# Two modulation chunks issued from ScalarE, chunk 3 in halves, the last expert's down chunks in quarters, two idle products in the routing

## The chip, the cores and the metric

One core of a Trainium2 chip runs the kernel. The metric is the device time of one execution in microseconds (us), taken as the median of several executions. The engines are TensorE (PE; PEld is its weight load), VectorE (DVE), ScalarE (ACT), GpSimd (POOL) and SyncE (SP); SPq is SyncE's instruction queue, from which every transfer of the kernel before is issued.

## The reference

One inference step of a two-layer backbone over 128 context tokens and 256 sample tokens, with a width of 1024, all in float32. What matters here is the start of a layer, its routing and its experts:

```
for l in range(2):                       # both token groups, same weights
    sh1, sc1, g1, sh2, sc2, g2 = split(silu(cond) @ w_ada[l] + b_ada[l])    # 1024 -> 6 * 1024
    h = rms_norm(x, norm1_g[l]) * (1 + sc1) + sh1
    z = h @ w_in[l]                      # then four token mixers, gates, w_branch, w_out
    x = x + g1 * mix
    h = rms_norm(x, norm2_g[l]) * (1 + sc2) + sh2
    aff = softmax(h @ w_router[l])       # 16 experts, each takes its top tokens
    for e in range(16):                  # 16 tokens of the context, 32 of the sample
        y = (silu(xs @ w_gate[l, e]) * (xs @ w_up[l, e])) @ w_down[l, e] * g
    x = x + g2 * scatter_add(y)
y = rms_norm(x, final_norm_g)
```

## The kernel before

The kernel is one program, written by hand for each engine, with semaphores between the engines. Each engine runs its part of the opening and then, for each of the two layers, the mixer and the experts.

**The opening** computes the modulation from `w_ada`, which is stored in twelve chunks of 512 columns (2048 KB each, 16 KB in each of 128 partitions). The first half of the shift and the scale come from chunks 0 and 2 (`opening_pe`), the second halves from chunks 1 and 3 (`ada_main` and `ada_mod` in `mixer_tensor`). The start of the first layer is `first_sync` on SP (all loads), `first_tensor` on PE (a small transposition of the conditioning, 9 idle products whose output nobody reads, then `opening_pe`), `first_scalar` on ACT (silu of the conditioning, the sums of squares of the three row tiles of X, the copies of the two chunk results out of PSUM, the scaling of the third row tile) and `first_vector` on DVE. The results of chunks 0 and 2 are copied by ACT and laid across partitions by PE (L707). Then DVE makes the gain of the norm (L727), and ACT and DVE modulate the first four column blocks of the transposed rows (L692, L695), while PE multiplies chunk 1, then chunk 3. The first tile of the input projection (L1034) needs the gains of chunk 3 as well. Of `w0`, the first chunk of `w_in`, the two halves are loaded right behind chunk 3.

**The mixer** is a long run of products on PE (L1034) with weights that ACT and POOL or DVE split in two parts.

**The routing** is the end of the mixer and the start of the experts. After the last router products (L1257) PE runs 3 idle products (L763), and then transposes the affinities (L1838), which DVE has written at L1766.

**The experts** use 96 chunks of 2048 KB in each layer (4 of gate and up, 2 of down for each of the 16 experts). SP issues their loads in a fixed order into nine places that are used in turn, each as soon as the chunk that stood there has been used. PE waits for each chunk in `gate_up` (L1898) and `down` (L1931). A product of a row of a chunk is two products of 512 columns. The chunks of the last expert stand at the end of the order. Number 93 (`LAST_UP`) is loaded in three parts with waits of their own, number 94 is one load with one wait, and number 95 (`LAST_DOWN`) is loaded as four quarters (L602) with a wait for each. In the first layer the parameters and chunks 0, 2, 1, 3 of the second layer's `w_ada` and the halves of its `w0` are issued behind them. After the last expert PE runs 2 idle products and combines the outputs (L1950); at the end of layer 2 the final norm follows.

Of the kernel before, what the change touches and what calls it, by code (L numbers as in the profile page):

```python
# [29 lines left out]
D = 1024  # L30
# [8 lines left out]
NE, FF = 16, 1024  # L39
# [101 lines left out]
def build(nc, A):  # L141
    ctx = ExitStack()
    with ctx:
# [5 lines left out]
        def sem(name):  # L149
# [5 lines left out]
                ("x_in", "const_in", "prm_in", "ada_in0", "ada_in1", "ada_in2", "ada_in3", "cond_in", "cond_t", "cond_zero", "cond_ready",  # L155
# [177 lines left out]
        down_land = [sem(f"down_land{r}") for r in range(4)]  # L333
# [153 lines left out]
        def layer(l):  # L487
# [85 lines left out]
            LAST_UP, LAST_DOWN = NE * PER - 3, NE * PER - 1  # L573
# [20 lines left out]
            def fetch(sp, x, src):  # L594
# [5 lines left out]
                if x == LAST_DOWN:  # L600
                    for r in range(4):
                        sp.dma_start(chunk_row(x, r), src[:, r * D:(r + 1) * D]).then_inc(down_land[r], 16)  # L602
                    return
# [39 lines left out]
            def chunk_landed(pe, x):  # L643

                if x == ONCE:
                    pe.wait_ge(once_land, 32 * (l + 1))
                    return
                if x in HALVED:
                    pe.wait_ge(half_land[x - RING - 1], 16 * (l + 1))
                at = turn(x) % RING  # L650
                a_layer = len([n for n in range(at, NE * PER - 1, RING) if n not in (turn(LAST_UP), turn(LAST_DOWN))])
                pe.wait_ge(e_land[at], (32 if PLACE[at] == LOW else 16) * (l * a_layer + turn(x) // RING + 1))
# [112 lines left out]
            def ada_products(ps, w):  # L765

                for k2 in range(2):
                    for j in range(4):
# [4 lines left out]
            def ada_main(pe, l, c):  # L773
# [3 lines left out]
                if c < 4:  # L777
                    pe.wait_ge(once[f"ada_in{c}"], l * 16 + 16)
                else:
                    landed(pe, name)  # L780
                close_tile(ada_products(ps, slot(name, CH)), name)
# [14 lines left out]
            def load_ada(eng, layer, c):  # L796

                eng.dma_start(ring[:, unit_at[f"ada{c}"][0], :], w_unit(layer, f"ada{c}")).then_inc(once[f"ada_in{c}"], 16)
# [21 lines left out]
            def first_sync(sp):  # L820
# [5 lines left out]
                for c in (0, 2):  # L826
                    load_ada(sp, 0, c)
# [19 lines left out]
            def first_scalar(act):  # L847
                act.wait_ge(once["cond_zero"], 2)
# [139 lines left out]
            def mixer_tensor(pe):  # L988
# [317 lines left out]
                idle_products(T.at["wo2_1"][0], 3)  # L1306
# [524 lines left out]
            def experts_tensor(pe):  # L1831
# [20 lines left out]
                for g in range(NE // GRP):  # L1852
# [55 lines left out]
                    def down(j):  # L1908
# [13 lines left out]
                        for k in range(KT):  # L1922
# [3 lines left out]
                            if x == LAST_DOWN:  # L1926
                                pe.wait_ge(down_land[k % 4], l * 16 + 16)
# [304 lines left out]
```

## Time and profile before

| | |
|---|---|
| median of 3 runs | 1655.64 us (1653.22 to 1657.33) |
| the profiled execution's own time | 1654.25 us |
| its span | 1652.1 us |
| PE busy | 1558.3 us (94%) |
| DVE, ACT, POOL busy | 525.9, 489.5, 353.2 us |
| bytes read from HBM | 533.05 MB, a mean of 324 GB/s with the written ones |

The profile is one execution. Its span is 2.15 us shorter than the time measured for that execution, and that time lies 1.39 us under the median of the runs. A busy PE in this table is not a PE at its peak, so the rows of single stretches say more than the 94%. All line numbers are those of the kernel before.

### The profile page before, as it was taken

What the parts mean: (1) busy time and instruction counts of PE and PEld (TensorE: products, weight loads), DVE (VectorE), ACT (ScalarE), POOL (GpSimd) and SP (SyncE); (2) the same over time, 40 slices, a digit from 0 to 9 for tenths busy, and PEclk for the clock granted to TensorE, in tenths of its full rate; (3) what the DMA queues carried; (4) which work ended last, traced back from release to release, by engine and by line L of the source; (5) the groups of instructions that cost most, each with busy time, mean ns of one, the idle gap of its engine ahead of it and who ended that gap; (6) DMA issues with size and microseconds to landing.
All of it is one profiled execution on the core that took longest, in us unless ns stands there. A gap on an engine that the chain in (4) does not pass through costs nothing.

```text
span 1652.1 us, 20149 instructions
## 1 busy us (share of the span) xinstructions
PE 1558.3 (94%) x8371; PEld 981.3 (59%) x8371; DVE 525.9 (32%) x865; ACT 489.5 (30%) x908; POOL 353.2 (21%) x196
## 2 busy tenths in 40 slices
PE   7999999999999998798899999999999999988986
PEld 4998898984444343243379988899744443423422
DVE  3644443633121121121148244446411212112013
ACT  4445444433111120121153545434321211211202
POOL 1654445720000000000035635468000000000000
PEclk9999999999999999999999999999999999999999
DMA  9734454379999999999994433635799999999995
GB/s 381 250 153 140 176 204 173 133 311 402 426 427 429 426 427 426 427 428 426 417 394 162 168 140 153 240 124 229 317 413 423 427 426 428 426 426 427 429 425 233
DMA packets 54546, 536.72 MB, mean 325 GB/s; under 512 B 13856, under 2 KB 14264, under 8 KB 21944
## 3 DMA queue, kind: packets, MB, share of 16 engines
q1 hardware_dynamic: 54456, 535.43, 78.8%
q8 instruction: 67, 1.10, 0.3%
q14 instruction: 23, 0.19, 0.0%
HBM read 533.05 MB, written 2.36 MB: 324 GB/s over the span
## 4 chain that ended last, share of the span: by engine, by line
PE 68%; DMA 26%; DVE 2%; ACT 1%; POOL 1%; issue 1%; SPq 1%; DVEq 0%; ACTq 0%
PE psum L1034 22%; PE psum L1898 16%; DMA ring<-in_w_e_down 9%; PE psum L1931 8%; DMA ring<-in_w_e_gu 6%; DMA arena<-in_w_e_down 5%; PE psum L1298 4%; PE psum L1230 3%; DMA ring<-in_w_ada 3%; PE psum L1858 3%; PE psum L1950 2%; DMA C<-in_w_e_down 2%; PE psum L769 2%; DMA ring<-in_w_in 1%; PE psum L763 1%
## 5 line engine op out<-in xcount | busy, mean ns | idle before, releaser
L1034 PE MATMUL psum<-HTH,WSR 128*128 128x384 f32 x1536 | 414.1, 342 | 2.1 <-ACT arena L692 1.6
L1898 PE MATMUL psum<-ring,arena 128*64 128x512 f32 x1504 | 340.7, 596 | 29.6 <-DMA ring<-in_w_e_gu 27.7
L1034 PEld LDWEIGHTS psum<-HTH,WSR 128*128 128x128 f32 x1536 | 280.8, 188 | 16.8 <-issue 12.8
L966 POOL TENSOR_TENSOR WSR<-ring,WSR 128x1024 fp32r<-128x1024 f32 x92 | 220.2, 2394 | 261.3 <-ACT WSR L1317 261.3
L1034 PE MATMUL psum<-HTL,WSR 128*128 128x384 f32 x768 | 259.6, 338 | 0.0
L1898 PEld LDWEIGHTS psum<-ring,arena 128*64 128x64 f32 x1504 | 113.3, 137 | 223.4 <-issue 179.8
L1931 PE MATMUL psum<-ring,arena 128*64 128x512 f32 x832 | 187.2, 595 | 12.1 <-DMA ring<-in_w_e_down 10.3
L1317 ACT ACTIVATE WSR<-ring 128x1024 fp32r<-128x1024 f32 x96 | 101.7, 1059 | 302.8 <-PE psum L1034 299.0
L2094 DVE TENSOR_TENSOR arena<-arena,psum 64x512 f32<-64x512 f32 x64 | 44.2, 690 | 410.2 <-PE psum L1898 223.5
L1034 PEld LDWEIGHTS psum<-HTL,WSR 128*128 128x128 f32 x768 | 144.9, 189 | 0.1
L1931 PEld LDWEIGHTS psum<-ring,arena 128*64 128x64 f32 x832 | 66.3, 137 | 111.2 <-issue 110.7
L1898 PE MATMUL psum<-arena 128*64 128x512 f32 x472 | 120.6, 596 | 6.6 <-DMA arena<-in_w_e_gu 6.0
L2077 DVE TENSOR_TENSOR arena<-psum,GROW 32x512 f32<-32x512 f32 x64 | 43.8, 684 | 231.3 <-PE psum L1931 230.7
L1993 ACT ACTIVATE arena<-psum 32x512 f32<-32x512 f32 x64 | 37.7, 589 | 260.8 <-PE psum L1931 260.3
L1988 ACT ACTIVATE arena<-psum 64x512 f32<-64x512 f32 x64 | 37.6, 588 | 254.7 <-PE psum L1898 254.6
L937 POOL MEMSET arena<- 128x888 f32 x2 | 2.1, 1040 | 502.6 <-PE psum L769 502.6
L692 ACT ACTIVATE arena<-psum,MOD,SC 128x128 f32<-128x128 f32 (+1 forms) x144 | 57.1, 460 | 133.5 <-PE psum L1858 128.1
L1898 PEld LDWEIGHTS psum<-arena 128*64 128x64 f32 x472 | 38.5, 137 | 73.3 <-issue 62.1
L1633 DVE TENSOR_TENSOR arena<-arena 128x384 f32<-128x384 f32 x48 | 78.7, 1640 | 1.7
L1858 PEld LDWEIGHTS psum<-arena,XN 128*128 128x128 f32 x384 | 46.9, 191 | 37.4 <-issue 37.4
L1630 DVE TENSOR_TENSOR arena<-arena,psum 128x384 f32<-128x384 f32 x48 | 26.6, 554 | 120.0 <-ACT arena L1432 106.4
L1566 DVE SCALAR_TENSOR_TENSOR psum<-arena,PRM,psum 128x414 f32<-128x414 f32 x116 | 64.7, 657 | 0.0
(230 smaller groups left out, 1736.3 us busy)
## 6 DMA issues: line engine op xcount, KB each, us to landing
ring<-in_w_e_gu SPq DMA_DIRECT2D x92, 2048.0 KB, 30.3
ring<-in_w_e_down SPq DMA_DIRECT2D x48, 2048.0 KB, 31.0
ring<-in_w_ada SPq DMA_DIRECT2D x24, 2048.0 KB, 12.6
ring<-in_w_in SPq DMA_DIRECT2D x22, 2048.0 KB, 9.0
arena<-in_w_e_gu SPq DMA_DIRECT2D x18, 2048.0 KB, 32.3
arena<-in_w_e_gu SPq DMA_DIRECT2D x12, 1536.0 KB, 25.0
arena<-in_w_e_down SPq DMA_DIRECT2D x6, 1536.0 KB, 28.2
ring<-in_w_branch SPq DMA_DIRECT2D x4, 2048.0 KB, 8.5
```

The source lines that it names most:

```text
L692: return nc.scalar.activation(dst, src, ACT.Identity, scale=SC[:, which, k, i:i + 1], bias=MOD[:, sec * KT + k, i:i + 1])
L966: nc.gpsimd.tensor_tensor(WSR[:, 1, i % 2], part_src(i), WSR[:, 0, i % 2].bitcast(F32), ALU.subtract).then_inc(S["w_rest"], 1)
L1034: ins = nc.tensor.matmul(ps[:, 0:TOK], WSR[:, w, i % 2, k, :], x[:, k, :], start=(k == 0 and w == 0 and x is HTH), stop=(k == KT - 1 and w ...
L1230: ins = nc.tensor.matmul(ps[:, 0:TOK], w[:, idx % 2, c, :], x[:, c, :], start=(ins is None), stop=(c == 1 and w is BWL))
L1298: ins = nc.tensor.matmul(ps[:, :], x[:, k, t, :], w[half][:, k, :], start=(k == 0 and turn == 0), stop=(k == KT - 1 and turn == 2))
L1317: nc.scalar.activation(WSR[:, 0, i % 2], part_src(i), ACT.Copy).then_inc(S["w_high"], 1)
L1566: ins = nc.vector.scalar_tensor_tensor(acc if k < CONV_K - 1 else ACC[:, c, :], U[:, c, k:k + AW], w, acc, ALU.mult, ALU.add)
L1633: nc.vector.tensor_tensor(MRG[:, k, :], MRG[:, k, :], GP[:, idx % 2, :], ALU.add).then_inc(S["gate_add"], 1)
L1858: ins = nc.tensor.matmul(ps[:, c0:c0 + P], XN[:, t, k * P:(k + 1) * P], SEL[:, AT_PLACE[t]].rearrange("p e s -> p (e s)"), start=(t != 2), ...
L1898: ins = nc.tensor.matmul(pb[half][64 * m:64 * m + 64, :], XE[:, k, j, :], w[:, half * CH:(half + 1) * CH], start=(k == 0), stop=(k == KT - 1))
L1931: ins = nc.tensor.matmul(ps[64 * half:64 * half + 64, :], XE[:, k, j, :], chunk_row(x, k % 4)[:, half * CH:(half + 1) * CH], start=(k == 0 ...
L2094: e_release(nc.vector.tensor_tensor(AA[0:64, cols], TMP[64:128, cols], ps[64:128, :], ALU.mult), f"gu{j}_{half}")
```

## The change

It has four parts. ScalarE's queue issues the loads of chunks 0 and 2 of the first layer's `w_ada`, ahead of its first computation; SP no longer issues them. Chunk 3 of `w_ada` is loaded as two halves in both layers, and its products wait for the first half ahead of the first four and for the second half ahead of the last four. Chunk 94 of each layer's experts, the first down chunk of the last expert, is loaded as four quarters with a wait for each, as chunk 95 is already. The routing runs 2 idle products, not 3.

```
-                for c in (0, 2):
-                    load_ada(sp, 0, c)
                 load_parameters(sp, 0)
                 for c in (1, 3):
                     load_ada(sp, 0, c)
...
             def first_scalar(act):
+                for c in (0, 2):
+                    load_ada(act, 0, c)
                 act.wait_ge(once["cond_zero"], 2)
...
             def load_ada(eng, layer, c):
-                eng.dma_start(ring[:, unit_at[f"ada{c}"][0], :], w_unit(layer, f"ada{c}")).then_inc(once[f"ada_in{c}"], 16)
+                at, image = unit_at[f"ada{c}"][0], w_unit(layer, f"ada{c}")
+                if c == 3:
+                    eng.dma_start(ring[:, at, 0:2 * D], image[:, 0:2 * D]).then_inc(once["ada_in3"], 16)
+                    eng.dma_start(ring[:, at, 2 * D:4 * D], image[:, 2 * D:4 * D]).then_inc(once["ada_in3b"], 16)
+                else:
+                    eng.dma_start(ring[:, at, :], image).then_inc(once[f"ada_in{c}"], 16)
...
-            def ada_products(ps, w):
+            def ada_products(ps, w, second=None):
                 for k2 in range(2):
+                    if k2 and second:
+                        second()
                     for j in range(4):
...
-            LAST_UP, LAST_DOWN = NE * PER - 3, NE * PER - 1
+            LAST_UP, LAST_DOWNS = NE * PER - 3, (NE * PER - 2, NE * PER - 1)
...
-                if x == LAST_DOWN:
+                if x in LAST_DOWNS:
                     for r in range(4):
-                        sp.dma_start(chunk_row(x, r), src[:, r * D:(r + 1) * D]).then_inc(down_land[r], 16)
+                        sp.dma_start(chunk_row(x, r), src[:, r * D:(r + 1) * D]).then_inc(down_land[x - LAST_DOWNS[0]][r], 16)
...
-                            if x == LAST_DOWN:
-                                pe.wait_ge(down_land[k % 4], l * 16 + 16)
+                            if x in LAST_DOWNS:
+                                pe.wait_ge(down_land[x - LAST_DOWNS[0]][k % 4], l * 16 + 16)
...
-                idle_products(T.at["wo2_1"][0], 3)
+                idle_products(T.at["wo2_1"][0], 2)
```

The first place is the start of the program on ScalarE. Before, its first instruction is the table load for the silu:

```order
L2156 UNCONDITIONAL_BRANCH [waits barrier_Pool_Activation_PE_DVE_SP_release]
L850 ACT_TABLE_LOAD [waits cond_t]
L850 ACTIVATE condT<-psum 128x8x2 [waits cond_zero]
L735 ACTIVATE XN,SS<-X 128x1024 [waits x_in]
L737 ACT_TABLE_LOAD
```

Now two loads of 2048 KB stand ahead of it, and they wait for nothing:

```order
L2167 UNCONDITIONAL_BRANCH [waits barrier_Pool_Activation_PE_DVE_SP_release]
L809 DMA ring<-in_w_ada 128x4096 x2
L861 ACT_TABLE_LOAD [waits cond_t]
L861 ACTIVATE condT<-psum 128x8x2 [waits cond_zero]
L735 ACTIVATE XN,SS<-X 128x1024 [waits x_in]
```

The two loads have moved from SP, where they stood sixth and seventh, behind the constants and X. The second place is that start on SP, before:

```order
L823 DMA C<-in_const 128x384
L824 DMA X<-in_x_prompt 128x1024
L825 DMA X<-in_x_sample 128x2x1024
L798 DMA ring<-in_w_ada 128x4096 x2
L818 DMA arena<-in_b_ada 48x128
```

and the same start now, up to the halves of `w0`:

```order
L834 DMA C<-in_const 128x384
L835 DMA X<-in_x_prompt 128x1024
L836 DMA X<-in_x_sample 128x2x1024
L829 DMA arena<-in_b_ada 48x128
L829 DMA arena<-in_norm_g 8x128 x2
L829 DMA arena<-in_conv_w 62x128
L829 DMA arena<-in_conv_b 2x128
L829 DMA arena<-in_conv_ln_g 2x128
L829 DMA arena<-in_conv_ln_b 2x128
L809 DMA ring<-in_w_ada 128x4096
L806 DMA ring<-in_w_ada 128x2048
L807 DMA ring<-in_w_ada 128x2048
```

The parameters follow X at once, then chunk 1 whole and chunk 3 as two loads. The third place is the end of the second layer's experts on PE, where the products of the down chunks 94 and 95 stand (the transpositions of the last expert's activations, L1917, are right ahead of them). Before:

```order
L1917 MATMUL psum<-C,arena 128x64 x3
L1931 MATMUL psum<-arena 64x512 [waits e_land3,e_free6,e_free5]
L1931 MATMUL psum<-arena 64x512 x7
L1931 MATMUL psum<-ring,arena 64x512 [waits down_land0,e_free7]
L1931 MATMUL psum<-ring,arena 64x512
```

and now:

```order
L1928 MATMUL psum<-C,arena 128x64 x3
L1942 MATMUL psum<-arena 64x512 [waits down_land0_0,e_free6,e_free5]
L1942 MATMUL psum<-arena 64x512
L1942 MATMUL psum<-arena 64x512 [waits down_land0_1]
L1942 MATMUL psum<-arena 64x512
L1942 MATMUL psum<-arena 64x512 [waits down_land0_2]
L1942 MATMUL psum<-arena 64x512
L1942 MATMUL psum<-arena 64x512 [waits down_land0_3]
L1942 MATMUL psum<-arena 64x512
L1942 MATMUL psum<-ring,arena 64x512 [waits down_land1_0,e_free7]
```

The one wait for the whole of chunk 94 has become four, each ahead of two products.

## Rows read from the trace of the kernel before

**Rows 1.** The page, part 2: busy tenths of the transfer engines in 40 equal slices

```profile
DMA  9734454379999999999994433635799999999995
```

**Rows 2.** Windows: length, busy us of five engines, granted clock, DMA share, GB/s

```profile
2.00:4.00 2.00, 0.00 (x0) 0.00 (x0) 0.00 (x0) 0.00 (x0) 0.00 (x0) 1.00 0.72 217
4.00:6.00 2.00, 0.26 (x1) 0.18 (x1) 0.00 (x0) 1.47 (x2) 0.00 (x0) 1.00 0.96 248
20.00:30.00 10.00, 9.03 (x72) 5.32 (x72) 4.39 (x12) 4.88 (x9) 2.08 (x2) 1.00 1.00 420
...
365.00:370.00 5.00, 5.00 (x33) 4.48 (x32) 1.01 (x3) 1.98 (x5) 0.00 (x0) 1.00 0.00 0
...
375.00:390.00 15.00, 13.15 (x67) 6.21 (x67) 10.33 (x29) 5.33 (x13) 0.00 (x0) 1.00 1.00 426
...
550.00:806.00 256.00, 228.26 (x1082) 90.52 (x1080) 41.30 (x65) 38.07 (x79) 0.00 (x0) 1.00 1.01 427
812.00:817.00 5.00, 3.88 (x24) 2.16 (x26) 1.11 (x2) 0.38 (x1) 0.00 (x0) 1.00 1.05 401
817.00:842.00 25.00, 24.02 (x146) 11.20 (x143) 14.03 (x28) 12.30 (x23) 3.40 (x3) 1.00 1.01 420
```

**Rows 3.** Timeline of the opening: start, us, instruction, idle before it and releaser

```profile
2.88 0.94 SPq L798 DMA_DIRECT2D ring<-in_w_ada  x2
...
4.13 0.26 PE L842 MATMUL psum<-C,XN 16*128 16x16 f32 x1 [4.13 <-DMA C<-in_const]
...
6.01 8.11 PE L763 MATMUL psum<-C 128*128 128x384 f32 x18 [1.62 <-ACT condT L850]
...
10.71 1.06 ACT L735 ACTIVATE XN<-X 128x1024 f32<-128x1024 f32 x1 [4.75 <-DMA X<-in_x_sample]
...
15.63 1.92 PE L769 MATMUL psum<-ring,condT 128*32 128x512 f32 x16 [1.51 <-DMA ring<-in_w_ada]
...
17.48 2.20 PE L763 MATMUL psum<-C 128*128 128x384 f32 x6
...
20.96 1.92 PE L769 MATMUL psum<-ring,condT 128*32 128x512 f32 x16 [1.27 <-DMA ring<-in_w_ada]
...
26.18 0.91 ACT L692 ACTIVATE arena<-psum,MOD,SC 128x128 f32<-128x128 f32 x2 [1.59 <-DVE SC L727]
...
29.64 1.02 PE L994 MATMUL psum<-C,arena 128*128 128x2 f32 x8
...
30.86 1.92 PE L769 MATMUL psum<-ring,condT 128*32 128x512 f32 x16 [0.20 <-DMA ring<-in_w_ada]
...
33.34 1.05 ACT L1317 ACTIVATE WSR<-ring 128x1024 fp32r<-128x1024 f32 x1
...
34.94 1.22 DVE L1520 TENSOR_TENSOR WSR<-ring,WSR 128x1024 fp32r<-128x1024 f32 x1
```

**Rows 4.** Timeline around the routing of layer 1

```profile
374.11 2.18 PE L763 MATMUL psum<-C 128*128 128x384 f32 x6
...
375.87 0.21 DVE L1766 TENSOR_TENSOR arena<-arena 128x48 f32<-128x48 f32 x1
...
376.23 0.38 PE L1838 MATMUL psum<-C,arena 128*16 128x128 f32 x2
```

**Rows 5.** Timeline around the end of layer 1's experts

```profile
814.29 3.65 PE L1931 MATMUL psum<-arena 128*64 128x512 f32 x16 [0.79 <-DMA arena<-in_w_e_down]
...
842.27 1.06 ACT L1317 ACTIVATE WSR<-ring 128x1024 fp32r<-128x1024 f32 x1 [3.73 <-DMA ring<-in_w_in]
```

**Rows 6.** Timeline around the end of layer 2's experts

```profile
1626.62 0.35 PE L1917 MATMUL psum<-C,arena 64*128 64x64 f32 x3
...
1627.77 5.35 PE L1931 MATMUL psum<-arena 128*64 128x512 f32 x16 [0.80 <-DMA arena<-in_w_e_down]
```

**Rows 7.** Windows ahead of and over chunk 94's products at the end of layer 2

```profile
1624.60:1628.00 3.40, 1.62 (x14) 1.19 (x14) 1.80 (x3) 0.97 (x2) 0.00 (x0) 1.00 0.98 398
1628.00:1631.50 3.50, 3.50 (x10) 1.19 (x8) 0.00 (x0) 0.00 (x0) 0.00 (x0) 0.51 0.58 233
```

More of the change, by code:

```diff
@@ L154, in build @@
         once = {n: ctx.enter_context(nc.semaphore(n)) for n in
-                ("x_in", "const_in", "prm_in", "ada_in0", "ada_in1", "ada_in2", "ada_in3", "cond_in", "cond_t", "cond_zero", "cond_ready",
+                ("x_in", "const_in", "prm_in", "ada_in0", "ada_in1", "ada_in2", "ada_in3", "ada_in3b", "cond_in", "cond_t", "cond_zero", "cond_ready",
                  "w_in0_0", "w_in0_1", "fin_g_in", "fin_y", "fin_out")}
@@ L332, in build @@
         up_land = [sem(f"up_land{r}") for r in range(2)]
-        down_land = [sem(f"down_land{r}") for r in range(4)]
+        down_land = [[sem(f"down_land{i}_{r}") for r in range(4)] for i in range(2)]
         e_full = [sem(f"e_full{b}") for b in range(8)]
@@ L650, in chunk_landed @@
                 at = turn(x) % RING
-                a_layer = len([n for n in range(at, NE * PER - 1, RING) if n not in (turn(LAST_UP), turn(LAST_DOWN))])
+                a_layer = len([n for n in range(at, NE * PER - 1, RING) if n not in (turn(LAST_UP), *map(turn, LAST_DOWNS))])
                 pe.wait_ge(e_land[at], (32 if PLACE[at] == LOW else 16) * (l * a_layer + turn(x) // RING + 1))
@@ L776, in ada_main @@
                 ps = open_tile(pe, name)
-                if c < 4:
+                second = None
+                if c == 3:
+                    pe.wait_ge(once["ada_in3"], l * 16 + 16)
+                    second = lambda: pe.wait_ge(once["ada_in3b"], l * 16 + 16)
+                elif c < 4:
                     pe.wait_ge(once[f"ada_in{c}"], l * 16 + 16)
@@ L780, in ada_main @@
                     landed(pe, name)
-                close_tile(ada_products(ps, slot(name, CH)), name)
+                close_tile(ada_products(ps, slot(name, CH), second), name)
             def ada_gate(pe, c):
@@ L796, in load_ada @@
             def load_ada(eng, layer, c):
-                eng.dma_start(ring[:, unit_at[f"ada{c}"][0], :], w_unit(layer, f"ada{c}")).then_inc(once[f"ada_in{c}"], 16)
+                at, image = unit_at[f"ada{c}"][0], w_unit(layer, f"ada{c}")
+                if c == 3:
+                    eng.dma_start(ring[:, at, 0:2 * D], image[:, 0:2 * D]).then_inc(once["ada_in3"], 16)
+                    eng.dma_start(ring[:, at, 2 * D:4 * D], image[:, 2 * D:4 * D]).then_inc(once["ada_in3b"], 16)
+                else:
+                    eng.dma_start(ring[:, at, :], image).then_inc(once[f"ada_in{c}"], 16)
             def load_first_weights(eng, layer):
```

## The prediction

> **What bounds the kernel now.** PE is busy for 94% of the span, which says little, so I read the slices first. Their DMA line shows two kinds of stretches: mixers, where the transfers run at three to seven tenths, and experts, where they stand at nine for 200 us on end [rows 1]. The windows tell which of the two limits: between 550 and 806 us the transfers move 427 GB/s at a share of 1.01 while PE idles for 28 of 256 us [rows 2]. There PE waits for chunks, and no saving on PE shortens anything. The stream of expert weights of layer 1 begins after a gap without any traffic (365 to 370 us), is full by 375 us [rows 2], and goes on without a break into the opening of layer 2: the window up to 842 us still shows a share of 1.01 at 420 GB/s [rows 2]. So the time falls in three parts: what lies ahead of an expert stream, the stream itself, which is a matter of bytes and rate, and what comes after it. A shift ahead of the first stream moves everything behind it, since the mixer is PE's and the stream starts where the mixer's end frees places. What PE gains inside a stream is lost to the next wait for a chunk. Only the last stream has nothing to stream behind it, so PE's last products count again.
>
> In the opening, the timeline shows two chains of nearly the same length. One is the transfers: the constants, X and four chunks in one queue, of which chunk 3 is the last, with PE waiting 0.20 us for it at 30.86 us. The other is the arithmetic: constants at 4.13 us, 9 idle products to 14.12, chunk 0's products at 15.63, 3 idle products, chunk 2's products at 20.96 us, gains, ACT's first modulation at 26.18, chunk 1's spreading (L994) done at 30.66 us [rows 3]. The slack between the chains is those 0.20 us.
>
> **The change part by part.**
>
> *Chunks 0 and 2 from ScalarE.* What SP saves is the 0.94 us of issuing two loads [rows 3]. The transfers have unused time at the start: they moved 217 and 248 GB/s in the windows from 2 to 6 us, against 420 from 20 to 30 us [rows 2]. That is 0.93 MB where 1.68 would go, or 1.8 us of stream. A second queue that is full at 2 us can return up to those 1.8 us to chunk 3 and to the halves of w0. But 4.19 MB (10.0 us at 420 GB/s) now compete with the constants and X instead of standing behind them, and the constants gate the idle products, which stand ahead of chunk 0's products on PE whether chunk 0 has landed or not. No row shows two queues at work, so I bound it by how the 16 transfer engines may share:
>
> - Row by row, one from each queue in turn. A row of a chunk is 16 KB, which at 420/16 = 26 GB/s takes 0.62 us; a row of the constants is 1.5 KB, 0.06 us. Each engine has 8 rows of the constants, so they need 8 x 0.68 = 5.4 us in place of 0.5: they land at about 9.0 us instead of 4.1, 4.9 us late. The idle products then end at 14.1 + 4.9 = 19.0 us; from the start of chunk 0's products to the end of the 3 idle ones it is 19.68 - 15.63 = 4.05 us, and so chunk 2's products start at 23.05 us, not 20.96: 2.1 us late [rows 3]. X follows, 24 rows of 4 KB for each engine, of which 8 still take turns with the chunks (8 x 0.78 us) and 16 go alone (16 x 0.16 us): 8.8 us more, so it lands near 18 instead of 10.7 us. ACT's three squares of 1.06 us, each with a root behind it, still end ahead of chunk 2's result.
> - By equal bytes. The constants lose only half a microsecond, but behind X it is chunk 1 on SP's queue that shares with chunk 2. Chunk 2's last byte is then about the 8.1th MB instead of the 6.0th, 5.1 us more of stream, less the 1.8 us returned: 3.3 us late.
>
> Both give a later chunk 2, by 2.1 and 3.3 us, and with it a later gain and chunk 1. After the 0.20 us of slack the products of chunk 3 start 1.9 to 3.1 us later. I take 1.9, since the profile counts the transfers in packets of a row. The lower bound is a sharing that costs nothing (the second rival), -2.3 us.
>
> *Chunk 3 in halves.* The first four products can run while the second half (2.5 us of stream) comes, and 0.96 of the 1.92 us come off the transfer chain [rows 3]. If the arithmetic chain is the late one, as above, both halves lie there already: 0. In layer 2, ACT waits 3.73 us for the first half of w0, until 842.27 us [rows 5], and copies chunk 3's result after that: 0 too.
>
> *Two idle products in the routing.* One of them is 2.18/3 = 0.73 us. The affinities are written at 376.08 us and their transposition starts at 376.23 [rows 4], so 0.15 us could be gained, in front of a stream that has been full since 375 us. PE reaches the wait for chunks before that stream ends, and the 0.15 us go there: 0 in each layer. The cover of the other 0.5 us is the softmax on DVE; a lower clock for the gather would cost PE a few microseconds, which the stream covers in the same way.
>
> *Chunk 94 in quarters.* In layer 1, PE waits 0.79 us for it [rows 5], but what follows is bound by the stream as far as ACT's 3.73 us of waiting, so the earlier start gives nothing. The cost is the stream's: the window in which chunk 95's quarters travel (rows of 4 KB) shows 401 GB/s against 427 with whole chunks [rows 2], so 2.10 MB take 5.2 us instead of 4.9: +0.3 us at the landing of w0 (bounds 0 and 0.5, the latter with chunk 3's halves at the same price). In layer 2, PE is through with its transpositions at 1626.97 us and starts at 1627.77, after 0.80 us of waiting [rows 6]. The first quarters are there by then, so the start moves to within the 0.20 us that PE stood before a chunk just landed [rows 3]: -0.6 us. The last quarter is needed 2.7 us after the start, so chunk 94 has no wait left, and chunk 95 has 3.65 us of cover.
>
> *The clock at the end.* These 16 products take 5.35 us in layer 2 and 3.65 us in layer 1 [rows 5, 6], because the granted clock is 0.51, the lower of its two levels (1.2 GHz), from 1628 to 1631.5 us [rows 7]. PE had been busy for only 1.62 of the 3.4 us just ahead [rows 7]; the same stretch of layer 1 kept the full clock. With 0.6 us less of idling the drop may stay away: 0 to -1.7 us. It came in one of two places, so I count half, -0.85.
>
> Sum against the profiled execution's own time: 1654.25 + 1.9 + 0.3 - 0.6 - 0.85 = 1655.0 us. The median of the runs shown lies 1.4 us above that execution, and they spread over 4.1 us; I leave the sum as it is.
>
> **The rivals.**
>
> - *The opening gets shorter.* If X and the constants are not held up (SP's queue served first, or enough spare in the engines), chunk 2 lands early, the arithmetic chain is freed down to the end of the idle products, 14.12 + 4.05 = 18.2 against 20.96 us, 2.75 us earlier, and the transfers return 1.8 us. The first half of w0 then limits: ACT splits it at 33.34 us and DVE starts at 34.94 [rows 3], so no more than 2.3 us can be had. The low rates before 6 us speak for it; that all transfers run at a share of 1.0 afterwards speaks against it, since what is brought forward pushes something back. With -1.8 the time is 1654.25 - 1.8 - 1.15 = 1651.3 us.
> - *The opening is held up by whole transfers, and the kernel is slower.* If each engine carries out its whole part of a load before it turns to the other queue, the constants come behind 10.0 us of chunks and land near 13.5 us, 9.4 us late. The idle products end at 23.5 us and chunk 2's products start at 27.6, 6.6 us late; with the slack, 1654.25 + 6.4 - 1.15 = 1659.5 us. It decides from a delay of the constants of 2.8 us, where the wait for chunk 2 (1.27 us) and that for chunk 0 (1.51 us) are used up. Nothing in the trace shows such large turns, and nothing excludes them. The Trainium skill, page "DMA: Bandwidth & Descriptors", section "Queues, rings and completion order", says that an engine goes round its queues packet by packet, a packet being typically 9 to 17 descriptors, and 8 rows with their completion would be one such packet: by that rule this rival would be the outcome. No run here shows it yet.
> - *The change does nothing here.* The order at the engines hardly changes and the chains keep their lengths: 1654.25 + 0 - 1.15 = 1653.1 us.
>
> **How the numbers follow.** Forecast 0.45 (opening 1.9 to 3.1 us later), shorter opening 0.33, no effect 0.10, whole transfers 0.12. Each has the clock's 0.85 us to either side, which gives 1654.1 to 1657.1 for the forecast alone. The range is 1650.6 to 1659.6 us, from the shorter opening to the whole transfers. A change of 0.3% is 5.0 us, about what a measurement of this kernel tells from none. Faster than 1650.7 takes the shorter opening at its bound of 2.3 us and the full clock, a fifth to a quarter of that case: 0.07. Slower than 1660.6 takes whole transfers with more delay than computed: 0.07. The rest, 0.86, is no change.
>
> **What would show it.** The start of the 9 idle products (6.01 us before): 10 to 11 if rows take turns, about 6.5 with equal bytes, 15 with whole transfers, unchanged in the shorter opening. ACT's first square (10.71 us): 12 to 18. The products of chunk 3 (30.86 us): near 32.8. The transposition at the routing 0.1 us nearer to the softmax, with no change at 550 us and later. In layer 2's opening, ACT still waiting for w0, 0.3 us further from the stream's start. At the end, chunk 94's products within 0.2 us of the transpositions, at either clock. The prediction is wrong if the opening moves by more than 4 us, or if the stream between 550 and 842 us changes its rate.

## The result and the profile after

The changed kernel, called after from here on, takes 1659.0 us (median of 20 runs, 1655.96 to 1663.17) against 1656.14 us for the kernel before (20 runs, 1652.84 to 1661.65). The ratio is 1.0017, with a 95% interval of 1.0009 to 1.0024: 2.8 us slower (1.5 to 4.0). That is within the 0.3% that the prediction called no change, but it is a loss that these runs resolve. The forecast of 1655.0 us lay 0.6 us below the 1655.64 us that were known of the kernel before, so it had the direction wrong. The profiled execution of after took 1658.33 us with a span of 1656.4 us, 4.3 us more than before.

The timeline of after in the opening (start, us, instruction, idle before it and releaser) answers to [rows 3]:

```profile
0.73 0.87 ACTq L809 DMA_DIRECT2D ring<-in_w_ada  x2
...
12.88 0.25 PE L851 MATMUL psum<-C,XN 16*128 16x16 f32 x1 [12.88 <-DMA C<-in_const]
...
14.75 8.96 PE L763 MATMUL psum<-C 128*128 128x384 f32 x18 [1.62 <-ACT condT L861]
...
18.16 1.06 ACT L735 ACTIVATE XN<-X 128x1024 f32<-128x1024 f32 x1 [3.46 <-DMA X<-in_x_sample]
...
23.64 1.92 PE L771 MATMUL psum<-ring,condT 128*32 128x512 f32 x16
...
27.62 1.92 PE L771 MATMUL psum<-ring,condT 128*32 128x512 f32 x16
...
32.84 0.91 ACT L692 ACTIVATE arena<-psum,MOD,SC 128x128 f32<-128x128 f32 x2 [1.59 <-DVE SC L727]
...
37.25 1.92 PE L771 MATMUL psum<-ring,condT 128*32 128x512 f32 x16
...
42.65 0.41 PE L1045 MATMUL psum<-HTH,WSR 128*128 128x384 f32 x1 [0.93 <-ACT arena L692]
```

In the kernel before, the first tile of the input projection stands here:

```profile
36.26 0.41 PE L1034 MATMUL psum<-HTH,WSR 128*128 128x384 f32 x1 [0.93 <-ACT arena L692]
```

The reader should look at the releasers, the names behind the arrows. The constants are used at 12.88 us, 8.75 us later than in [rows 3]. From there to chunk 3's products PE never waits for a chunk again: the brackets with `ring<-in_w_ada` are gone, since each chunk lies in place when PE comes to it. The chain is now arithmetic alone, and it began late. Chunk 2's products start 6.66 us later (27.62 against 20.96), chunk 3's 6.39 us (37.25 against 30.86), and the first tile of the input projection 6.39 us (42.65 against 36.26).

How this came about is in the queues' share of the transfer engines, in five stretches of after. The columns are packets, MB and share of the 16 engines (a packet is one row, or one of 4 bytes, of which each engine has one behind its part of a load: 16 for the constants' 128 rows); q10 is ScalarE's queue, q1 is SP's. From 2 to 3 us and from 3 to 4 us there is only q10:

```profile
q10 hardware_dynamic: 9, 0.15, 52.1%
...
q10 hardware_dynamic: 22, 0.36, 85.4%
```

From 5 to 6 us, then from 6 to 8, then from 8 to 10 us:

```profile
q10 hardware_dynamic: 26, 0.43, 99.8%
q1 hardware_dynamic: 13, 0.01, 3.5%
...
q10 hardware_dynamic: 57, 0.77, 90.0%
q1 hardware_dynamic: 58, 0.08, 10.3%
...
q10 hardware_dynamic: 54, 0.79, 91.8%
q1 hardware_dynamic: 52, 0.08, 10.6%
```

57 packets against 58, and 54 against 52 (47 and 48 of ScalarE's are rows of 16 KB, 49 and 52 of SP's are rows of the constants): the engines take one packet from each queue in turn. A row of a chunk has 16 KB and one of the constants 1.5 KB, so SP's queue moves a tenth of the bytes. But the turns begin only after 5 us. Up to then ScalarE's queue has moved 65 rows (10, 9, 22 and 24 packets in the stretches 0:2, 2:3, 3:4 and 4:5), about four for each engine, and SP's queue nothing of the constants, though SP had issued them at 1.53 us. And they last beyond 10 us. The packets of both queues from 10 to 12 us:

```profile
DMA packets 94, 0.84 MB, mean 420 GB/s; under 512 B 14, under 2 KB 35, under 8 KB 48
```

The 21 packets between 512 B and 2 KB are the last rows of the constants. The packets' own times in the trace give the first of the 128 rows at 5.60 us and the last at 11.64 us, where the kernel before has 2.51 and 3.64 us.

The rate of the transfers did rise where the prediction saw unused time, from 217 and 248 GB/s [rows 2] to 254 and 416. It was of no use, because it moved bytes that nobody waited for. The windows of after (length, busy us of PE, PEld, DVE, ACT and POOL, granted clock, share of the transfer engines, GB/s):

```profile
2.00:4.00 2.00, 0.00 (x0) 0.00 (x0) 0.00 (x0) 0.00 (x0) 0.00 (x0) 1.00 0.69 254
4.00:6.00 2.00, 0.00 (x0) 0.00 (x0) 0.00 (x0) 0.00 (x0) 0.00 (x0) 1.00 0.98 416
...
550.00:806.00 256.00, 229.64 (x1090) 91.48 (x1088) 41.27 (x65) 38.07 (x79) 0.00 (x0) 1.00 1.01 427
```

The last row shows the expert stream at the same 427 GB/s as before. At the end of layer 2 the timeline answers to [rows 6]:

```profile
1633.56 0.35 PE L1928 MATMUL psum<-C,arena 64*128 64x64 f32 x3
1633.83 3.65 PE L1942 MATMUL psum<-arena 128*64 128x512 f32 x16
```

The down products follow the transpositions without a wait, and take 3.65 us instead of 5.35: the granted clock stays at its upper level.

### The profile page after: what moved, and what is told of

It is laid out like the page before. It is cut to its first block, busy times and chain, and to the rows that moved or that the text cites. A ratio compares the mean times of both kernels' runs of the same rounds, so it can differ in the third digit from the quotient of the medians.

```text
span 1656.4 us, 20149 instructions
## 1 busy us (share of the span) xinstructions
PE 1556.2 (94%) x8367; PEld 977.2 (59%) x8367; DVE 526.0 (32%) x865; ACT 489.8 (30%) x908; POOL 353.2 (21%) x196
## 3 DMA queue, kind: packets, MB, share of 16 engines
q10 hardware_dynamic: 288, 4.19, 0.6%
## 4 chain that ended last, share of the span: by engine, by line
PE 68%; DMA 24%; DVE 2%; ACT 2%; SPq 2%; POOL 1%; issue 1%; DVEq 0%; ACTq 0%
PE psum L1045 22%; PE psum L1909 17%; DMA ring<-in_w_e_down 12%; DMA ring<-in_w_e_gu 9%; PE psum L1942 7%; PE psum L1309 4%; PE psum L1241 3%; PE psum L1869 3%; PE psum L771 2%; PE psum L1961 2%; SPq L602 2%; DMA ring<-in_w_ada 2%; PE psum L763 1%; DMA ring<-in_w_in 1%; POOL WSR L977 1%
## 5 line engine op out<-in xcount | busy, mean ns | idle before, releaser
L2105 DVE TENSOR_TENSOR arena<-arena,psum 64x512 f32<-64x512 f32 x64 | 44.1, 690 | 411.6 <-PE psum L1909 224.9
```

Of the source, the lines that this page charges most:

```text
L2105: e_release(nc.vector.tensor_tensor(AA[0:64, cols], TMP[64:128, cols], ps[64:128, :], ALU.mult), f"gu{j}_{half}")
```

## The experiments

Each kernel was timed against the kernel before on the same chip, and each ratio comes with its 95% interval. The ratio is estimated from all the runs and isn't the quotient of the two medians printed beside it: for e3 the medians alone would give 0.9987 and 2.1 us in place of 0.9980 and 3.3. The microseconds faster or slower are those of the ratio. Two questions were open after the result: why the opening was so late, and whether a late opening reaches the end at all or is taken up by the streams. The measured 2.8 us are less than half of the 6.39 us by which the opening is late. Runs e1, e2, e5 and e6 answer the second, e3, e7, e8, e11 and e12 price the other parts of the change, and e4, e9 and e10 look at how two queues share.

**e1, only ScalarE's issue.** The kernel before, with nothing but this part of the change:

```
-                for c in (0, 2):
-                    load_ada(sp, 0, c)
                 load_parameters(sp, 0)
...
             def first_scalar(act):
+                for c in (0, 2):
+                    load_ada(act, 0, c)
```

> Only the first part: ScalarE's queue issues chunks 0 and 2 of layer 1. Theory one (the constants and X are held up behind both chunks and the delay carries to the end): the 9 idle products start near 14.7 us and the first L1034 product stands near 42.7 us as in the changed kernel, against 36.3 before, and the time is 5.5 to 7 us over before. Theory two (most of an opening delay is absorbed further on): the same opening, but only 2 to 4 us over before.

Measured: 1661.28 us against 1655.4 us, ratio 1.0036 (1.0022 to 1.0049), 5.9 us slower. The constants are used at 12.77 us, and the first tile of the projection starts at 42.57 us. The opening and the time are as theory one says. The ScalarE part alone costs twice what the whole change costs.

**e2, the changed kernel without it.** Chunks 0 and 2 go back to SP's queue, and halves, quarters and two idle products stay:

```
             def first_scalar(act):
-                for c in (0, 2):
-                    load_ada(act, 0, c)
...
+                for c in (0, 2):
+                    load_ada(sp, 0, c)
                 load_parameters(sp, 0)
```

> The changed kernel with chunks 0 and 2 back on SP's queue; chunk 3 in halves, chunk 94 in quarters and two idle products stay. Theory one: the opening is as before (within 1 us), and the rest of the change is worth 2 to 4 us, which is how 6.4 us of delay became 2.8 us: the time is 2 to 4 us under before. Theory two: the rest is worth 1.2 us at most, and the time is within 1.2 us of before.

Measured: 1653.19 us against 1655.4 us, ratio 0.9982 (0.9973 to 0.9992), 3.0 us faster. That is theory one. 5.9 us from e1 less 3.0 us is 2.9 us, beside the whole change's 2.8. The two halves of the change add up, though so close an agreement is luck: e1's interval alone is 3.6 to 8.1 us. The end of layer 2 in e2:

```profile
1629.44 0.34 PE L1928 MATMUL psum<-C,arena 64*128 64x64 f32 x3
1629.72 3.65 PE L1942 MATMUL psum<-arena 128*64 128x512 f32 x16
```

**e5, the kernel before once more,** as a measure of scatter.

> The kernel before once more, for a second profile and for how far two sets of runs of the same kernel differ. All theories: a ratio of 1.000 within 0.001; where the clock is at its lower level in the experts and in the opening of layer 2 differs from the first profile, by 1 to 4 us of span in total.

Measured: 1655.53 us against 1655.4 us, ratio 1.0003 (0.9993 to 1.0012). Its landmarks lie within 0.4 us of [rows 3 to 6]: chunk 94's products start at 1627.41 us and take 5.35 us. The two spans differ by 0.4 us, less than the 1 to 4 us expected.

**e6, a late opening with the transfers untouched.** 23 idle products in place of 9 ahead of chunk 0:

```
-                idle_products(5, 9)
+                idle_products(5, 23)
```

> The kernel before with 23 idle products in the opening instead of 9, so that chunk 0's products start near 23.6 us as in the changed kernel, with every transfer as before. Theory one: the first L1034 product is some 6.5 us later and the time 5.5 to 7 us over before. Theory two: the opening is as late, but the time only 2 to 4 us over before.

Measured: 1662.05 us against 1655.4 us, ratio 1.0041 (1.0029 to 1.0054), 6.8 us slower. The timeline of e6 shows what was delayed, and what was not:

```profile
4.05 0.25 PE L842 MATMUL psum<-C,XN 16*128 16x16 f32 x1 [4.05 <-DMA C<-in_const]
...
10.29 1.06 ACT L735 ACTIVATE XN<-X 128x1024 f32<-128x1024 f32 x1 [4.42 <-DMA X<-in_x_sample]
...
36.04 1.92 PE L769 MATMUL psum<-ring,condT 128*32 128x512 f32 x16
...
41.44 0.41 PE L1034 MATMUL psum<-HTH,WSR 128*128 128x384 f32 x1 [0.93 <-ACT arena L692]
```

Constants and X come as before, chunk 3's products are 5.2 us later, and the first tile of the projection too (6.5 had been aimed at). The time went up by about that or more (the interval is 4.8 to 8.9 us), as theory one says. No part of such a delay is seen to be taken up behind the opening, and once the opening is late no further contention of transfers is needed to explain the loss of e1.

**e3, only chunk 94 in quarters:**

```
-                if x == LAST_DOWN:
+                if x in LAST_DOWNS:
                     for r in range(4):
...
-                            if x == LAST_DOWN:
-                                pe.wait_ge(down_land[k % 4], l * 16 + 16)
+                            if x in LAST_DOWNS:
+                                pe.wait_ge(down_land[x - LAST_DOWNS[0]][k % 4], l * 16 + 16)
```

> Only chunk 94 in quarters, in both layers. Theory one (the end of layer 2 gives the gain: the wait of 0.8 us goes, and with it the drop of the clock that all four profiles with the single wait show there): chunk 94's products follow the transpositions at once and take 3.65 us, the kernel is 2.3 to 3.0 us under before. Theory two (the clock there is chance, 0.6 us for the wait alone and the stream's price of 0.3 us against it): within 1 us of before.

Measured: 1654.36 us against 1656.49 us, ratio 0.9980 (0.9967 to 0.9993), 3.3 us faster. The products of chunk 94 follow the transpositions at once and take 3.65 us in both layers, as theory one says.

**e7, only two idle products in the routing:**

```
-                idle_products(T.at["wo2_1"][0], 3)
+                idle_products(T.at["wo2_1"][0], 2)
```

> Only two idle products in the routing, in both layers. Theory one: the stream of expert weights hides it, within 0.7 us of before. Theory two: the routing's shorter chain reaches the end, up to 1 us under before. A third: PE idles before the transposition, the clock drops in the experts' first products, and the kernel is 1 us or more over before.

Measured: 1655.2 us against 1656.49 us, ratio 0.9990 (0.9981 to 0.9999). The interval only just excludes 1. Its profile offers no place for a gain: the routing's idle products start at 375.71 us, no earlier than in [rows 4]. The two take 2.91 us, at a granted clock of 0.50. But e1's three ran at 0.50 as well (4.19 us), so one product fewer is not shown to be the cause.

**e8, only chunk 3 in halves** (the edit is the part of the diff on `load_ada` and `ada_products`).

> Only chunk 3 in halves, in both layers. With the arithmetic on time, the first four products of chunk 3 run before the second half lands: the first L1034 product of layer 1 is 0 to 0.9 us earlier. Theory one: 0.5 to 0.9 us under before. Theory two (8 KB rows cost the transfers as much, or another wait takes over): within 0.4 us of before. Layer 2's opening is bound by the first half of w0 in either.

Measured: 1656.16 us against 1656.49 us, ratio 1.0003 (0.9994 to 1.0013). No gain is seen, but the interval reaches down to 1.0 us under before and so doesn't exclude theory one.

**e11, quarters and two idle products together,** without the halves.

> The kernel before with chunk 94 in quarters and two idle products, nothing else. Theory one (the gain is the end of layer 2, the halves are worth nothing): 2 to 3.5 us under before, the same as with the halves. Theory two (the halves count with the opening on time): 1 us less gain than with them.

Measured: 1654.22 us against 1655.46 us, ratio 0.9991 (0.9981 to 1.0001). At 1.5 us that is less than either theory's gain with the halves, and no better than e3, so the two idle products are not seen to add anything to the quarters. The two estimates of the quarters (0.9980 and 0.9991) show how well such a size is known.

**e12, a filler in place of the quarters.** The kernel before, with one more idle product (two instructions) ahead of the single wait for chunk 94:

```
                                 e_close(ins, at)
+                        if g * GRP + j == NE - 1:
+                            idle_products(0, 1)
                         ps = e_open(pe, g, f"y{j}")
```

> The kernel before with one idle product between the last expert's transpositions and the single wait for chunk 94, in both layers; it fills most of the 0.8 us of idling and leaves the wait. Theory one (PE's idling ahead of chunk 94 lets the clock fall): the products of chunk 94 take 3.65 us at the end of layer 2 in this profile, and the kernel is 0.8 to 1.7 us under before. Theory two (the clock falls there for another reason, or the earlier two pauses of 0.7 and 0.3 us suffice): 5.35 us again and no change.

Measured: 1654.39 us against 1655.46 us, ratio 0.9994 (0.9983 to 1.0004). The timeline of its last expert:

```profile
1629.13 0.35 PE L1917 MATMUL psum<-C,arena 64*128 64x64 f32 x3
1629.41 0.91 PE L763 MATMUL psum<-C 128*128 128x384 f32 x2
1630.30 3.65 PE L1933 MATMUL psum<-arena 128*64 128x512 f32 x16
```

With the 0.8 us filled, the products take 3.65 us though they start no earlier. That is theory one, in both layers of this profile. Two places alone could be chance, since the clock stayed up in five of sixteen places with the gap open; what e12 adds is that the clock's term and the wait's term of the quarters can be told apart. The time's own gain, 1.0 us at face value, is inside the scatter.

The profiles price the two terms better than the times do. The last down chunk ahead of the last expert stands here in the kernel before:

```profile
1607.98 3.65 PE L1931 MATMUL psum<-ring,arena 128*64 128x512 f32 x16 [1.24 <-DMA ring<-in_w_e_down]
```

The stretch from its start to the end of the span has the same length in all kernels of one kind. With the single wait and the lower clock it is 44.0 to 44.1 us (the kernel before, e1, e4, e5, e6, e7), with the single wait and the upper clock 42.4 us (e8, e10, e12), and with quarters 41.5 us (after, e2, e3, e9, e11). So the clock's drop costs 1.7 us where it happens, and the wait costs 0.9 us.

**e4, ScalarE issues late.** As e1, but ScalarE first waits for the constants:

```
             def first_scalar(act):
+                act.wait_ge(once["const_in"], 16)
+                for c in (0, 2):
+                    load_ada(act, 0, c)
```

> ScalarE issues chunks 0 and 2, but only once the constants have landed, at about 4.2 us, when SP has issued X and is at the parameters. Theory one (the transfer engines serve what was issued first, whatever the queue): X lands near 10.5 us and chunk 0 near 15.5 us as before, the opening and the time are within 1 us of before. Theory two (each engine goes round its queues): X shares with the chunks and lands at 12 us if by bytes, at 14 us or later if by rows or by whole transfers; the opening is 1 to 5 us later by that alone.

Measured: 1667.59 us against 1656.49 us, ratio 1.0072 (1.0056 to 1.0089), 11.9 us slower: the slowest of all. The constants and X are safe, as the timeline shows, but the chunks are not:

```profile
4.52 0.86 ACTq L798 DMA_DIRECT2D ring<-in_w_ada  x2
...
4.63 0.25 PE L840 MATMUL psum<-C,XN 16*128 16x16 f32 x1 [4.63 <-DMA C<-in_const]
...
9.37 1.06 ACT L735 ACTIVATE XN<-X 128x1024 f32<-128x1024 f32 x1 [2.42 <-DMA X<-in_x_sample]
...
18.67 3.64 PE L769 MATMUL psum<-ring,condT 128*32 128x512 f32 x16 [4.01 <-DMA ring<-in_w_ada]
...
28.47 3.64 PE L769 MATMUL psum<-ring,condT 128*32 128x512 f32 x16 [3.23 <-DMA ring<-in_w_ada]
```

Theory one is out: chunk 0 is used at 18.67 us, not at 15.5. But X comes at 9.37 us, earlier than theory two has it in any form. ScalarE issued at 4.52 us, and the first of its rows ran only at 7.39 us, when most of X was through. The queues' shares from 7.0 to 7.4 us:

```profile
q1 hardware_dynamic: 50, 0.16, 98.9%
q10 hardware_dynamic: 1, 0.02, 13.4%
```

Here it is ScalarE's queue, filled second, that starts late. Chunk 2 is used 7.5 us later than in [rows 3]. The queues' shares from 9 to 11 us say why:

```profile
q10 hardware_dynamic: 26, 0.43, 50.4%
q1 hardware_dynamic: 31, 0.41, 49.2%
```

Now both queues have rows of 16 KB (26 against 25, and a few small ones of the parameters), and each gets half of the engines. Chunk 1, which is needed last but one, travels at the same rate as chunk 0. PE then stands still for 4.0 and 3.2 us, and both groups of products run at the lower clock (3.64 us in place of 1.92). The window of the first group:

```profile
18.67:22.20 3.53, 3.53 (x16) 0.59 (x16) 0.00 (x0) 0.00 (x0) 0.00 (x0) 0.50 0.99 422
```

The first tile of the projection starts at 49.12 us, 12.9 us late, far more than the 1 to 5 us expected.

**e9, only chunk 0 from ScalarE, as four quarters.** The changed kernel with chunk 2 back on SP; the rows of chunk 0 have 4 KB:

```
-                for c in (0, 2):
-                    load_ada(act, 0, c)
+                for c in (0,):
+                    for r in range(4):
+                        cols = slice(r * D, (r + 1) * D)
+                        act.dma_start(ring[:, unit_at[f"ada{c}"][0], cols], w_unit(0, f"ada{c}")[:, cols]).then_inc(once[f"ada_in{c}"], 16)
...
+                load_ada(sp, 0, 2)
                 load_parameters(sp, 0)
```

PE's wait for chunk 0 counts the four parts.

> The changed kernel with only chunk 0 on ScalarE's queue, as four quarters (rows of 4 KB); chunk 2 is back on SP's queue behind X. Theory one (the engines take one row from each queue in turn, so that short rows on ScalarE's queue hold up SP's little): the constants land at 5 to 6.5 us, X at 12 to 14 us, chunk 2 not later than before, the opening within 1 us of before, and the time 2 to 4 us under before. Theory two (what is issued first is served first, or whole transfers take turns): the constants land behind chunk 0 at 7.5 us or later, the opening is 1 us or more later and the time 0 to 2 us under before.

Measured: 1654.17 us against 1655.46 us, ratio 0.9986 (0.9976 to 0.9996). That is no better than e2, where ScalarE issues nothing. The constants are used at 7.90 us, chunk 2's products start at 22.79 us, and the first tile of the projection at 37.82 us, 1.6 us late. For the constants and the opening these are the numbers of theory two. But first issued, first served is not what the packets show. The queues' shares, first from 2 to 3 us (q10 alone), then from 6 to 8 us:

```profile
q10 hardware_dynamic: 51, 0.21, 92.2%
...
q10 hardware_dynamic: 114, 0.45, 56.4%
q1 hardware_dynamic: 115, 0.37, 45.7%
```

Turn by turn again, 114 packets against 115, and with rows of 4 KB SP's queue gets 0.37 MB instead of 0.08 in the same 2 us. The head start is there as well, and it isn't a number of rows: by 5 us ScalarE's queue has moved 230 packets here (11, 51, 57 and 111), of which some 214 are rows of 4 KB, against 65 of the large ones. The turns are not always one to one, however. From 5 to 6 us, while the constants go through:

```profile
q10 hardware_dynamic: 68, 0.22, 54.9%
q1 hardware_dynamic: 110, 0.16, 46.3%
```

Of these, 53 are rows of 4 KB and 104 rows of 1.5 KB. In e10 it is 59 against 106 in the same stretch. Why two of the small rows go for one of 4 KB here, and one for one of 16 KB in after, these runs do not say.

**e10, chunks 0 and 2 from ScalarE, both in quarters,** in a single run, otherwise as the kernel before (the loop above over `(0, 2)`).

> The kernel before with chunks 0 and 2 on ScalarE's queue, each as four quarters (rows of 4 KB). Theory one (row by row, with a head start of about four rows): the constants land at 5 to 6.5 us, X at 12 to 14 us, and chunk 2 late, since behind X the 16 KB rows of chunk 1 on SP's queue take four fifths against its 4 KB rows: chunk 2's products start at 25 us or later. Theory two (what is issued first is served first): the constants again near 12.9 us.

Measured: 1665.92 us against 1655.46 us. The constants come at 7.60 us, later than theory one's 5 to 6.5 and far ahead of theory two's 12.9. Chunk 2 pays, as theory one says, since its rows of 4 KB take turns with chunk 1's rows of 16 KB (from 18 to 22 us ScalarE's queue has 19.4% of the engines, SP's 82.6%):

```profile
7.60 0.25 PE L840 MATMUL psum<-C,XN 16*128 16x16 f32 x1 [7.60 <-DMA C<-in_const]
...
29.89 3.38 PE L769 MATMUL psum<-ring,condT 128*32 128x512 f32 x16 [8.94 <-DMA ring<-in_w_ada]
```

Row size is a weight here. The queue with the smaller rows moves fewer bytes, whichever it is.

## Why the prediction was wrong

**The opening: the turns were sized rightly, but the sum had no late start and one turn too few.** The step that failed reads: "they land at about 9.0 us instead of 4.1, 4.9 us late". They were 8.75 us late. The prediction counted eight turns of 0.68 us, 5.4 us in place of 0.5, and added the difference to the time of the kernel before. That term came out: the constants' rows ran from 5.60 to 11.64 us, 6.04 us in place of 1.13 (2.51 to 3.64). Both are 0.6 us longer than counted, and the difference is the same 4.9 us. Two terms stood at nothing. The first row ran at 5.60 us and not at 2.51, 3.1 us later; nothing in the sum lets a second queue start late. And from the last row to the use it took 1.24 us and not 0.49, 0.75 us more. Most of that is one turn that the prediction left out: the last of the constants' 4-byte packets ran 0.67 us behind the last row (at 12.31 us), where it ran 0.06 us behind it before (at 3.70), and a row of 16 KB took 0.61 us. 3.1 + 4.9 + 0.75 gives the 8.75 us.

From the 8.75 us to the 6.39 us at chunk 3's products the prediction's own working holds: the waits of 1.51 and 1.27 us for chunks 0 and 2 are used up, as it said, and the slack of 0.20 us too. That leaves 5.8 us, and the 9 idle products took 0.85 us longer (8.96 us instead of the 8.11 of [rows 3]), which no term foresaw; together 6.6 us, against 6.39 on the timeline. This is scatter and not the change: the same products take 7.59 us in e1 and 9.10 in e9, and 7.95 (e5) to 9.13 (e11) in kernels whose opening is untouched. The rows of their 18 weight loads (two for each product) show where the time goes. The first loads stand 0.64 us apart and the rest about 0.32 us: 6 of the 18 are slow ones in e1, 7 in before, 10 in after and e9. The granted clock reads 1.00 throughout, so these runs do not say why. The range for this term, 1.9 to 3.1 us, was too narrow, and its upper bound rested on another sharing, not on a later start of the same one. The prediction calls itself wrong if the opening moves by more than 4 us, and it moved by 6.39. X's first square, forecast near 18 us, came at 18.16, but that agreement is luck: the constants were 3.9 us later than forecast (12.88 against 9.0), and X took 5.3 us behind them in place of 8.8.

**The direction was also a matter of the starting point.** The prediction's terms add up to +0.75 us, a slower kernel. It set them on the profiled execution's 1654.25 us, said that the median lay 1.4 us higher, and left the sum as it was. On the median of 1655.64 us the same terms give 1656.4 us: the right direction, and a quarter of the 2.8 us.

**The rival "held up by whole transfers" had the right number for the wrong reason.** It priced 6.4 us for the opening, and 6.39 us came; its sign, idle products near 15 us, was met as well (14.75). That is luck. Its mechanism, that an engine carries out its whole part of a load before it turns, is refuted by the equal packet counts in after, e4 and e9. The condition it named, a delay of the constants by more than 2.8 us, is the one that decided. The rule of the Trainium skill that the prediction weighed there ("DMA: Bandwidth & Descriptors", section "Queues, rings and completion order": turns of a packet, typically 9 to 17 descriptors) does not show in these counts, where a turn is one packet of one row as the profile counts them; the measurement decides. Nor is that rule the same as this rival, as the prediction has it: turns of eight rows would have put the constants behind chunk 0's eight rows on each engine, 5.0 us, and not behind both chunks' 10.0.

**Does the delay reach the end?** The prediction let it through in full, and that stands: e1's first tile of the projection is 6.3 us late and the kernel 5.9 us slower, e6's 5.2 us late and 6.8 us slower. A reading in which the streams take up most of it falls with e6, whose interval begins at 4.8 us.

**The shorter opening** didn't come. The 1.8 us of unused transfer time were used (416 GB/s from 4 to 6 us), but for chunks, while the chain hung on 192 KB of constants.

**The end of layer 2: right in its parts, too small in its sum.** Forecast: -0.6 us for the wait, -0.85 us for the clock as half of 1.7, and +0.3 us for the stream, -1.15 us together. Measured for the parts without ScalarE: -3.0 us (e2), -3.3 us (e3) and -1.5 us (e11, 0.0009 of 1656). The single wait for chunk 94 cost PE 0.8 us, and the clock dropped behind it at the end of layer 2 in before, e1, e4, e5, e6 and e7. The timeline of e1:

```profile
1635.19 5.35 PE L1931 MATMUL psum<-arena 128*64 128x512 f32 x16 [0.78 <-DMA arena<-in_w_e_down]
```

In e8 and e10 it kept its upper level there, so six of eight. With quarters, products of 3.65 us stand in all ten places of after, e2, e3, e9 and e11, and with e12's filler in both of its two. So the drop was the rule there and not one case in two: 1.7 us where it comes, and 1.3 us on the average of these eight. The wait's term is -0.9 us, not -0.6: from the start of the down chunk before it to the start of chunk 94's products, e2 has 18.89 us and before 19.79, and the five profiles with quarters and the nine without agree with these two within 0.1 us. The stream's +0.3 us is right: from the same down chunk in layer 1 to w0's first split, the five kernels with quarters take 47.61 to 47.77 us and the nine with a whole chunk 94 take 47.24 to 47.67 us, 0.26 us less in the mean. 0.9 + 1.3 - 0.3 gives 1.9 us, which lies among the measured 1.5 to 3.3.

**Halves and idle products.** Forecast 0 for both. The halves are at 1.0003 (e8), which fits but is not precise enough to show it. In the routing of after the affinities are written at 383.47 us and their transposition starts at 383.62 us, the same 0.15 us as in [rows 4]; so the 0.15 us, counted as what could be gained, are there with two idle products as with three. PE had even stood idle for 0.58 us ahead of the transposition in after. What e7's 0.9990 is made of stays open; e11 against e3 speaks for scatter.

**The sum again.** With 6.0 us for the opening (e1's 5.9, e6's 6.8, 6.39 on the timeline) and 1.5 to 3.3 us off at the end, the change should cost 2.7 to 4.5 us on the median, and it costs 2.8 (1.5 to 4.0). The profiled execution's landmarks can't be added up as finely: after is 7.40 us late at the routing (381.51 against 374.11), 8.57 us late at w0 in layer 2's opening and 6.06 us late at chunk 94 (1633.83 against 1627.77). The differences between them, 1 to 2.5 us, are of the size by which short stretches at the lower clock move single executions: from w0's first split in layer 2 to the last down chunk ahead of the last expert, the fourteen profiles take 763.8 (e1) to 767.8 us (e12), and those two have the same code there. In e3, for one, the stretch from 24 to 28 us has a granted clock of 0.64, where before has 1.00:

```profile
24.00:28.00 4.00, 4.00 (x25) 3.39 (x28) 2.13 (x8) 2.37 (x6) 0.42 (x1) 0.64 0.96 408
```

What sets the length of the head start is not settled: SP's constants started at 4.8 to 5.6 us with rows of 16 KB and of 4 KB ahead, and with 65 or some 214 rows moved by 5 us. It doesn't belong to ScalarE's queue as such, since in e4 that queue was the late one.

## What to carry to other kernels

A second queue does not make full transfer engines faster (423 and 433 GB/s from 6 to 10 us in after, 420 from 20 to 30 us in [rows 2]): it decides whose bytes come first, row by row, so a small load with short rows that gates the program must not share the transfer engines with large rows that nobody waits for yet. Before moving a load, ask which transfer the first instruction of the chain waits for, and give the bound of a "shared" transfer a term for a late start, not only for slower progress. Of this change, the version to keep is the one without ScalarE's issue (e2, 0.9982 of the kernel before; the quarters alone, e3 with 0.9980, can't be told from it): splitting the wait ahead of a stretch of PE work with nothing to stream behind it pays both for the wait and for the clock.

## What the runs showed of the hardware that was not expected

- **The queue that is filled second starts some 2 to 3 us late.** In before, the first row of the constants ran at 2.51 us, 1.0 us after SP issued them. In after, ScalarE's first row ran 1.0 us after its issue (0.73 and 1.76 us), but the constants, issued at 1.53 us as before, ran their first row at 5.60 us. In e9 and e10, with rows of 4 KB ahead, it ran at 4.80 and 5.25 us, and the constants were used at 7.90 and 7.60 us. In e4 SP's queue was filled first, and ScalarE's first row came 2.9 us after its issue (4.52 and 7.39 us).
- **Turns of one packet, a row.** 57 to 58 and 54 to 52 packets at 16 KB against 1.5 KB, 114 to 115 at 4 KB, 26 to 31 at 16 KB against 16 KB and the rest of the parameters. The shares in bytes follow the row sizes. The exception is rows of 4 KB against 1.5 KB, with 53 against 104 rows (e9) and 59 against 106 (e10) from 5 to 6 us.
- **Less than a microsecond of standing ahead of a wait costs 1.7 us of clock.** The 16 products of chunk 94 took 5.35 us at a granted clock that had fallen to its lower level (1.2 GHz), as in [rows 7], and 3.65 us at the upper (2.4 GHz) when one idle product of 0.91 us stood in the gap (e12). It isn't certain each time: counting both layers, the drop came behind 11 of 16 such waits in the eight profiles that have them (once in part, with 5.00 us), and in none of the twelve places where the gap was closed by quarters or by the filler.
